# A recurrent and attention block on eight cores: second pair's output tiles in the last pair, another order of loads, a weight bank freed sooner, idle matmuls

## Chip, cores and metric

The program runs on the 8 cores of one Trainium2 chip. The time is that of the device, in microseconds, from start to end of the slowest core. Each core is given a window of 512 tokens that ends with its own block of 128, runs the recurrence over the window and everything behind it for the last 256 or 128 tokens, and 64 tokens of each core are kept. The weights are the same for all, and every core streams all of them from HBM.

## The reference

Model width 1024, sequence 512, fp32. Cut to what matters:

```python
x = x + gated_deltanet_mixer(rms_norm(x, a_norm), ...)       # 8 heads, dk 128, dv 256
k_band, v_band = shared_kv(x, kv_norm, w_kv, k_gain)
x = x + swa_sink_mixer(rms_norm(x, b_norm), ...)             # windowed attention, 32 heads
x = x + 0.5 * swiglu_ffn(...)                                # feed-forward 0
x = x + pool_mixer(...)
x = x + 0.5 * swiglu_ffn(...)                                # 1
x = x + 0.5 * swiglu_ffn(...)                                # 2
x = x + conformer_conv(...)
x = x + 0.5 * swiglu_ffn(...)                                # 3
return rmsnorm(x, final_g)

# inside gated_deltanet_mixer, after projection, short convolution and silu:
lower = where(strict, beta * (k @ k.T) * decay, 0)           # 64 x 64 in each chunk and head
sol = triangular_solve(lower, [v * beta, k * beta * exp(g)])
v_new = u - w @ S ; o = q_dec @ S + (q @ k.T * decay) @ v_new
S = S * g_last + k_dec.T @ v_new
out = (rms_norm(o) * silu(z)) @ w_out                        # 2048 -> 1024, added to x
```

## The kernel before, in words

Part A is the recurrent layer. Its 8 heads run as four pairs i = 0 to 3 (`A_PAIRS`), each a turn of `pe_a`, `act_a`, `dve_a` and `gp_a`. Weights come as 1 MB tiles through a ring `w_raw` of five slots (`W_RING`), in the order of the string `TILES`. An I tile is a tile of the input projection: `round_tile` (ACT, L556) makes its high part, `split_tile` (DVE, L561) its low part, and TensorE multiplies it in 16 filling pieces of three terms each (L844 to L846), which `pe_filler` deals out between the recurrence's own products by calls `fill(n)`. An F tile ("fed") is an output tile of an earlier pair, multiplied in raw fp32 by `out_product` (L576) from `att`, in pieces too: `pe_fed` gives 8 blocks d to two tiles, each block two pieces, and `add_fed` (DVE, L624) adds a block to `xT`. Blocks alternate between two banks, so block d waits until the add of block d-2 is done (`fed_free`). An O tile is an output tile of the last pair itself (`pe_tile`, and `add_chunks` at L590 for its adds).

A pair's inverse of the 64 x 64 triangles is built by levels. In pairs 1 and 2 the rows up to 16 are solved by substitution on VectorE (`by_rows`, L1423 to L1470) and TensorE has only the products of level 4 on (A4 at L941, X4 at L948); in the last pair (`by_levels`) levels 1 to 4 are TensorE products too: A_l (L941), VectorE's masking U_l (L1403), X_l (L948), VectorE's subtraction and transposition T_l (L1411, L1397). Level 5 and 6 follow (L958 to L988), then the product called `nw` (L995) and a loop over chunks c (L1003 to L1026). The call `held_adds(n)` in VectorE's code puts the add of block n at that place. Before, pair 1 multiplies pair 0's output tiles, pair 2 those of pair 1, and the last pair those of pair 2 (8 blocks), then its own two.

Part T is the keys and values of the shared attention, one tile `IN_KV` (`act_keys`, `dve_keys`, `pe_keys`), then attention B in 8 steps, feed-forward 0, pool, feed-forward 1 and 2, convolution (two pointwise products around a depthwise one) and feed-forward 3. All stream weights into two rings: `in_raw`, three slots of 2 MB in two halves (`IN_RAW`), with `high_in` (ACT, L1989) and `low_in` (DVE, L1995) for each half, and `out_raw`, four slots of 1 MB (`OUT_RAW`), with `high_out` (L2009) and `low_out` (L2013). An input tile is 24 products on TensorE (L2043 to L2045), an output tile 12 (L2060). A feed-forward part has 11 input and 11 output tiles; an output tile is multiplied after the hidden block (`hid`) that it takes.

The order of all loads is that of SP's instructions, made in `load_order()`: a list `use` in the order of use, sorted by when the ring's slot is left by its tile before (L305). DMA issues of SP are in that order, each behind the wait for its slot. The order inside each other engine is the order in which its functions are written. `in_hi` of the first tile shares its bank with part A's weights, so `high_in` waits at n = 0 for `a_multiplied`, the last tile of A. `pe_b` is B's loop; behind step 7 it has 20 idle matmuls (`pe_warm`) and the products of the last hidden blocks.

## Time and profile before

| what | value |
|---|---|
| time, three runs | 1200.75, 1200.26, 1199.3 us; median 1200.26 |
| profiled execution | 1210.91 us, its span 1208.9 us (core 6) |
| spans of cores 0 to 7 | 1175.5, 1192.3, 1196.7, 1179.7, 1193.4, 1188.9, 1208.9, 1195.5 us |
| granted clock of cores 0 to 7 | 0.962, 0.956, 0.952, 0.960, 0.957, 0.956, 0.932, 0.934 |
| busy on core 6 | TensorE 90%, VectorE 68%, ScalarE 56% of the span |
| moved | 226.86 MB, mean 188 GB/s |
| pairs of A (core 6) | third about 276 to 392 us, last about 392 to 475 |
| ends of feed-forward 0, 1, 2, 3 | 767.1, 896.9, 1013.8, 1203.0 us |

The profile is one execution, read on its slowest core. Times in its rows are from the start of the span. In a timeline the first column is the start, the second the time until the end of the last instruction of the row, then engine, line of the kernel, operation, output and inputs, form and count. A square bracket at the end is idle time of the engine ahead of the row and what ended it ("issue": nothing that the profile shows). One fp32 product of `out_product` stands as two records in the trace, so a piece of two products is x4. PE, DVE, ACT and SP are TensorE, VectorE, ScalarE and SyncE.

### The profile page before, as it was taken

Reading aid. Unit: us, or ns where it says so; the run is one execution under the profiler, and the core shown is the slowest. Engines: PE = TensorE matmul, PEld = TensorE weight load, DVE = VectorE, ACT = ScalarE, POOL = GpSimd, SP = SyncE. Lnnn points to the kernel's source line nnn. Section 1 sums busy time; section 2 is a strip of 40 time slices with the busy share of each in tenths; the row PEclk is TensorE's granted clock in tenths of the full one; section 3 lists DMA queues with packets and bytes.
Section 4 is the critical chain, followed back from the end, with each engine's and each line's share of the span. In section 5 each row is a group of like instructions: output and inputs, shape, how many; then the busy total and the mean of one; then the engine's idle time right before and its main releaser. Section 6 shows DMA issues by size and latency. Waiting matters only on the chain.

```text
span 1208.9 us, 17068 instructions; the slowest of 8 cores (1175.5 to 1208.9 us)
## 1 busy us (share of the span) xinstructions
PE 1085.7 (90%) x6725; PEld 904.7 (75%) x6725; DVE 819.8 (68%) x1325; ACT 676.2 (56%) x978; POOL 44.4 (4%) x101
## 2 busy tenths in 40 slices
PE   7989989899989878969988998899969977999996
PEld 6768879788878767747877886778757865798885
DVE  4769567446845643759864875588749865885976
ACT  4664274237324602747763764387549865783764
POOL 4000000000000000101001000000000000000000
PEclk9989998788889989989998998899979998999999
DMA  8324142323313350499844999679989996805993
GB/s 223 102 73 140 37 104 75 100 71 105 102 39 105 123 159 1 120 285 257 283 173 124 317 312 317 227 223 316 316 293 292 314 300 243 276 1 197 312 323 125
DMA packets 128914, 226.86 MB, mean 188 GB/s; under 512 B 7393, under 2 KB 68299, under 8 KB 128835
## 3 DMA queue, kind: packets, MB, share of 16 engines
q1 hardware_dynamic: 125423, 214.69, 55.9%
q0 software_dynamic: 2880, 9.93, 3.6%
q10 hardware_dynamic: 532, 1.15, 0.3%
q8 instruction: 54, 0.88, 0.3%
q14 instruction: 25, 0.20, 0.0%
HBM read 225.14 MB, written 0.61 MB: 187 GB/s over the span
## 4 chain that ended last, share of the span: by engine, by line
PE 59%; DVE 11%; issue 11%; DMA 8%; ACT 5%; SPq 5%; POOL 0%; DVEq 0%; POOLq 0%; ACTq 0%
PE ps L2060 8%; PE ps L576 6%; PE ps L2043 5%; PE ps L2045 5%; PE ps L2044 5%; PE ps L844 4%; PE ps L846 4%; PE ps L845 4%; DMA out_raw<-in_ffn_w_out_dram 4%; PE ps L2152 2%; DVE xT L2766 2%; SPq L1963 2%; SPq L1969 1%; DVE out_lo L2013 1%; DVE w_lo L561 1%
## 5 line engine op out<-in xcount | busy, mean ns | idle before, releaser
L1995 DVE TENSOR_TENSOR in_lo<-in_raw,in_hi 128x2048 fp32r<-128x2048 f32 x114 | 258.6, 2288 | 79.6 <-ACT in_hi L1989 79.5
L1989 ACT ACTIVATE in_hi<-in_raw 128x2048 fp32r<-128x2048 f32 x114 | 216.3, 1919 | 100.5 <-DMA in_raw<-in_ffn_w_in_dram 67.1
L2043 PE MATMUL ps<-in_hi,s_hi 128*128 128x512 f32 x448 | 178.3, 398 | 10.9 <-DVE in_lo L1995 6.7
L2045 PE MATMUL ps<-in_hi,s_lo 128*128 128x512 f32 x448 | 174.8, 390 | 0.0
L2044 PE MATMUL ps<-in_lo,s_hi 128*128 128x512 f32 x448 | 174.6, 390 | 0.0
L844 PE MATMUL ps<-h_hi,w_hi 128*128 128x512 f32 (+2 forms) x368 | 146.0, 397 | 12.9 <-DVE w_lo L561 10.1
L2013 DVE TENSOR_TENSOR out_lo<-out_raw,out_hi 128x2048 fp32r<-128x2048 f32 x55 | 125.6, 2286 | 40.0 <-ACT out_hi L2009 39.9
L846 PE MATMUL ps<-h_hi,w_lo 128*128 128x512 f32 (+2 forms) x368 | 129.6, 352 | 0.0
L845 PE MATMUL ps<-h_lo,w_hi 128*128 128x512 f32 (+2 forms) x368 | 129.5, 352 | 0.0
L2009 ACT ACTIVATE out_hi<-out_raw 128x2048 fp32r<-128x2048 f32 x55 | 104.5, 1906 | 33.8 <-DMA out_raw<-in_ffn_w_out_dram 33.8
L2043 PEld LDWEIGHTS ps<-in_hi,s_hi 128*128 128x128 f32 x448 | 84.2, 188 | 36.5 <-issue 15.6
L2060 PE MATMUL ps<-out_hi,hid_hi 128*128 128x512 f32 x208 | 76.2, 441 | 36.4 <-DVE out_lo L2013 32.7
L2045 PEld LDWEIGHTS ps<-in_hi,s_lo 128*128 128x128 f32 x448 | 84.1, 188 | 18.0
L2044 PEld LDWEIGHTS ps<-in_lo,s_hi 128*128 128x128 f32 x448 | 84.2, 188 | 16.4
L844 PEld LDWEIGHTS ps<-h_hi,w_hi 128*128 128x128 f32 x368 | 74.2, 202 | 24.3 <-DVE w_lo L561 11.3
L845 PEld LDWEIGHTS ps<-h_lo,w_hi 128*128 128x128 f32 x368 | 74.4, 202 | 8.6
L846 PEld LDWEIGHTS ps<-h_hi,w_lo 128*128 128x128 f32 x368 | 74.1, 201 | 8.3
L576 PE MATMUL ps<-att,w_raw 128*128 128x256 f32 x256 | 74.2, 430 | 3.1 <-issue 3.1
L2060 PEld LDWEIGHTS ps<-out_hi,hid_hi 128*128 128x128 f32 x208 | 40.6, 208 | 47.4 <-issue 36.2
L2060 PE MATMUL ps<-out_lo,hid_hi 128*128 128x512 f32 x208 | 72.4, 423 | 0.0
L2060 PE MATMUL ps<-out_hi,hid_lo 128*128 128x512 f32 x208 | 71.4, 418 | 0.0
L576 PEld LDWEIGHTS ps<-att,w_raw 128*128 128x128 f32 x256 | 51.4, 216 | 10.0 <-issue 3.5
(372 smaller groups left out, 1710.0 us busy)
## 6 DMA issues: line engine op xcount, KB each, us to landing
in_raw<-in_ffn_w_in_dram SPq DMA_DIRECT2D x176, 512.0 KB, 10.4
out_raw<-in_ffn_w_out_dram SPq DMA_DIRECT2D x44, 1024.0 KB, 13.9
w_raw<-in_a_w_in_dram SPq DMA_DIRECT2D x24, 1024.0 KB, 7.1
in_raw<-in_b_w_in_dram SPq DMA_DIRECT2D x32, 512.0 KB, 10.3
w_raw<-in_a_w_out_dram SPq DMA_DIRECT2D x8, 1024.0 KB, 5.7
out_raw<-in_b_w_out_dram SPq DMA_DIRECT2D x8, 1024.0 KB, 9.4
in_raw<-in_conv_w_pw_dram SPq DMA_DIRECT2D x16, 512.0 KB, 10.7
bias<-rel_scratch POOLq DMA_DIRECT2D x8, 512.0 KB, 10.3
```

The costliest lines, as they stand in the source:

```text
L576: ins = nc.tensor.matmul(dst, w_raw[:, raw_slot(t), k * D + n * P:k * D + n * P + P], att[:, 2 * a + k], start=k == 0, stop=k == 1)
L844: nc.tensor.matmul(dst, wh[:, w], h_hi[:, k, r], start=k == 0, stop=False)
L845: nc.tensor.matmul(dst, wh[:, w], h_lo[:, k, r], start=False, stop=False)
L846: ins = nc.tensor.matmul(dst, wl[:, w], h_hi[:, k, r], start=False, stop=k == KC - 1)
L1989: nc.scalar.activation(in_half(in_hi[:, n % 2], half, is_wide(n)), in_half(in_raw[:, n % IN_RAW], half, is_wide(n)), ACT.Copy).then_inc(in ...
L1995: nc.vector.tensor_tensor(in_half(in_lo[:, n % IN_RAW], half, is_wide(n)), in_half(in_raw[:, n % IN_RAW], half, is_wide(n)), in_half(in_hi ...
L2009: nc.scalar.activation(out_high_part(o), out_raw[:, o % OUT_RAW], ACT.Copy).then_inc(out_high, 1)
L2013: nc.vector.tensor_tensor(out_lo[:, o % OUT_RAW], out_raw[:, o % OUT_RAW], out_high_part(o).bitcast(F32), ALU.subtract).then_inc(out_low, 1)
L2043: nc.tensor.matmul(dst, high(k), chunk(w_high, k), start=k == 0, stop=False)
L2044: nc.tensor.matmul(dst, high(k), chunk(w_low, k), start=False, stop=False)
L2045: ins = nc.tensor.matmul(dst, low(k), chunk(w_high, k), start=False, stop=k == KC - 1)
L2060: return nc.tensor.matmul(ps[:, 6 + half], h, w[:, k, HALVES[half]], start=first and k == term == 0, stop=last and (k, term) == (1, 2))
```

## The change

Five edits. (1) `TILES` is built from `PAIR_TILES`: pair 2 has no F tiles, the last pair has four. Pair 1's output tiles (source 0 of pair 1's fed blocks is still pair 0) are multiplied in the last pair, with pair 2's, in 16 blocks. `att` gets a slot for even and odd pairs, `fed_pair` is true for pair 1 alone, and `middle_pair` (pairs 1 and 2) keeps what `fed_pair` stood for besides. Pair 2 has `fill(20)` where its fed pieces were. Numbers of `fill` in pair 0 and the last pair change; in the last pair two blocks a level are held, and VectorE adds one ahead of X_l and one behind T_l. `split_tile` of pair 2's third and fourth tile moves into the substitution; `rounded(4)` and `take(0)` on ACT move. (2) 16 idle matmuls stand ahead of the O tiles, behind a wait for all fed blocks. (3) `high_in` of the first tile waits for tile `T_END - 3` only, the keys' tile is rounded and split between the adds of the last output tiles. (4) `load_order()` sorts two kinds of tile later. (5) `pe_b` has more idle matmuls at its end.

```diff
-FED_BODY = "IIFFIIII"
-TILES = "IIII" + "IIIIII" + FED_BODY * (A_PAIRS - 2) + "IIFFOO"
+PAIR_TILES = ("IIIIII", "IIFFIIII", "IIIIII", "IIFFFFOO")
+TILES = "IIII" + "".join(PAIR_TILES)
...
-    order = sorted(use, key=lambda u: (place.get((u[0], u[1] - ring[u[0]]), -1), place[u]))
+    after = {("in", n0 + k): ("out", o - OUT_RAW) for n0, o in ((IN_FF[1], OUT_POOL), (IN_FF[2], OUT_FF[2] - 1), (IN_PW1, OUT_PW2 - 1))
+             for k in range(IN_RAW)}
+    after.update({("out", k): ("in", k) for k in range(1, OUT_RAW)})
+
+    def free(u):
+        return max(place.get((u[0], u[1] - ring[u[0]]), -1), place[after[u]] if u in after else -1)
+
+    order = sorted(use, key=lambda u: (free(u), place[u]))
...
         def pe_fed(pe, i, d):
-            t = a_tile(6 + d // 4, i - 1)
+            source, part = (0, d) if fed_pair(i) else (1 + d // 8, d % 8)
+            t = a_tile(6 + part // 4, source)
...
-            if fed:
+            if fed_pair(i):
...
+            elif middle:
+                fill(20)
...
-            ahead = 1 if last_pair(i) else 2
+            ahead = 2
...
-                fill(ahead if last_pair(i) else 2 if fed else 51)
+                fill(5 if last_pair(i) and l == 1 else ahead if last_pair(i) else 2 if middle else 49)
...
+                pe.wait_ge(fed_free, 4 * fed_before(T_END))
+                for _ in range(16):
+                    nc.tensor.matmul(ps[:, 0, 0:P], ident[:], ident[:], start=True, stop=True)
...
+                    held_adds(2 * l - 2)
...
-                    held_adds(l - 2)
+                    held_adds(2 * l - 1)
...
-                    if fed and s == 10:
+                    if middle and s == (10 if fed else 4):
                         split(2)
...
+                    if i == 2 and s == 10:
+                        split(3)
...
-                add_chunks(dve, t, range(0, 8))
-                add_chunks(dve, t + 1, range(8))
+                add_chunks(dve, t, range(0, 4))
+                low_in(dve, IN_KV, (0,))
+                add_chunks(dve, t, range(4, 8))
+                add_chunks(dve, t + 1, range(0, 1))
+                low_in(dve, IN_KV, (1,))
+                add_chunks(dve, t + 1, range(1, 8))
...
-                a_multiplied(act)
+                multiplied(act, T_END - 3 if n == 0 else T_END - 1)
...
+                if j > B_STEPS:
+                    pe_warm(pe, 8, 0)
...
+                if j == B_STEPS + 2:
+                    pe_warm(pe, 16, 0)
```

TensorE in levels 1 and 2 of the last pair, before (L576 fed piece, L941 A_l, L948 X_l, L932 transposes):

```order
L576 MATMUL ps<-att,w_raw 128x256 x2
L948 MATMUL ps<-b_wide 32x32 x32
L576 MATMUL ps<-att,w_raw 128x256 x2
L941 MATMUL ps<-b_wide,lower_T 32x32 x32
L576 MATMUL ps<-att,w_raw 128x256 x2
L948 MATMUL ps<-b_wide 32x32 x32
L932 MATMUL ps<-ident,qkv 128x128 x8
L576 MATMUL ps<-att,w_raw 128x256 x2
L941 MATMUL ps<-b_wide,lower_T 32x32 x32
```

and with the change (L581, L957, L964 and L948 are the same four):

```order
L581 MATMUL ps<-att,w_raw 128x256 x8
L957 MATMUL ps<-b_wide,lower_T 32x32 x32
L581 MATMUL ps<-att,w_raw 128x256 x4
L964 MATMUL ps<-b_wide 32x32 x32
L581 MATMUL ps<-att,w_raw 128x256 x4
L957 MATMUL ps<-b_wide,lower_T 32x32 x32
L581 MATMUL ps<-att,w_raw 128x256 x4
L964 MATMUL ps<-b_wide 32x32 x32
L948 MATMUL ps<-ident,qkv 128x128 x8
```

Ahead of A1 four pieces now stand where one stood, and between the level's products four matmuls (two pieces) for two.

VectorE in the same levels, before (L1411 and L1397 T_l, L1366 and L1367 the work on keys, L1403 U_l, L624 the add of a block):

```order
L1411 TENSOR_TENSOR b_wide<-b_wide,ps 128x256
L1397 STREAM_TRANSPOSE b_wide<-b_wide 128x256
L1366 TENSOR_TENSOR expg<-ps,gate_beta_exp 128x512
L1367 TENSOR_TENSOR k_dec<-ps,gate_k_decay 128x512
L1403 TENSOR_TENSOR b_wide<-ps,block_mask 128x256
L1366 TENSOR_TENSOR expg<-ps,gate_beta_exp 128x512
L1367 TENSOR_TENSOR k_dec<-ps,gate_k_decay 128x512
L1411 TENSOR_TENSOR b_wide<-b_wide,ps 128x256
L1397 STREAM_TRANSPOSE b_wide<-b_wide 128x256
L624 TENSOR_TENSOR xT<-xT,ps 128x2x256
L1403 TENSOR_TENSOR b_wide<-ps,block_mask 128x256
```

and with the change (L1431, L1416, L1385, L1386, L1422 and L634):

```order
L1431 TENSOR_TENSOR b_wide<-b_wide,ps 128x256
L1416 STREAM_TRANSPOSE b_wide<-b_wide 128x256
L1385 TENSOR_TENSOR expg<-ps,gate_beta_exp 128x512
L1386 TENSOR_TENSOR k_dec<-ps,gate_k_decay 128x512
L634 TENSOR_TENSOR xT<-xT,ps 128x2x256
L1422 TENSOR_TENSOR b_wide<-ps,block_mask 128x256
L1385 TENSOR_TENSOR expg<-ps,gate_beta_exp 128x512
L1386 TENSOR_TENSOR k_dec<-ps,gate_k_decay 128x512
L634 TENSOR_TENSOR xT<-xT,ps 128x2x256
L1431 TENSOR_TENSOR b_wide<-b_wide,ps 128x256
L1416 STREAM_TRANSPOSE b_wide<-b_wide 128x256
L634 TENSOR_TENSOR xT<-xT,ps 128x2x256
```

An add now stands on both sides of each T_l, behind the level's other work.

SP's loads at the end of feed-forward 0, before (x4 is one input tile in four DMAs):

```order
L1979 DMA out_raw<-in_ffn_w_out_dram 128x2x1024
L1969 DMA in_raw<-in_ffn_w_in_dram 128x4x256 x4
L1979 DMA out_raw<-in_ffn_w_out_dram 128x2x1024
L1963 DMA in_raw<-in_ffn_w_in_dram 128x2x512 x4
L1979 DMA out_raw<-in_ffn_w_out_dram 128x2x1024
L1963 DMA in_raw<-in_ffn_w_in_dram 128x2x512 x4
L1979 DMA out_raw<-in_ffn_w_out_dram 128x2x1024
L1963 DMA in_raw<-in_ffn_w_in_dram 128x2x512 x4
L1979 DMA out_raw<-in_pool_w_dram 128x8x256
L1979 DMA out_raw<-in_ffn_w_out_dram 128x2x1024 x4
```

and with the change:

```order
L2005 DMA out_raw<-in_ffn_w_out_dram 128x2x1024
L1989 DMA in_raw<-in_ffn_w_in_dram 128x2x512 x4
L2005 DMA out_raw<-in_ffn_w_out_dram 128x2x1024
L1989 DMA in_raw<-in_ffn_w_in_dram 128x2x512 x4
L2005 DMA out_raw<-in_ffn_w_out_dram 128x2x1024
L1995 DMA in_raw<-in_ffn_w_in_dram 128x4x256 x4
L2005 DMA out_raw<-in_ffn_w_out_dram 128x2x1024 x3
L2005 DMA out_raw<-in_pool_w_dram 128x8x256
L1989 DMA in_raw<-in_ffn_w_in_dram 128x2x512 x12
L2005 DMA out_raw<-in_ffn_w_out_dram 128x2x1024 x4
```

The last three output tiles now follow each other, with the pool's tile, and the following part's three input tiles come behind them. The same holds at the ends of feed-forward 1 and 2; in B the order now is in3, in4, out1, in5, out2, in6, out3, where out1 to out3 came ahead of in3.

## Rows read from the trace of the kernel before

**Rows 1.** Page, part 4: chain that ended last, by engine, shares of the span.

```profile
PE 59%; DVE 11%; issue 11%; DMA 8%; ACT 5%; SPq 5%; POOL 0%; DVEq 0%; POOLq 0%; ACTq 0%
```

**Rows 2.** Windows, core 6: us, busy (count) by engine, PEclk, DMA share, GB/s.

```profile
276.00:392.00 116.00, 110.50 (x776) 95.98 (x775) 75.52 (x164) 51.71 (x89) 1.05 (x2) 0.89 0.29 91
392.00:475.00 83.00, 68.06 (x945) 56.59 (x944) 39.82 (x76) 31.40 (x64) 0.00 (x0) 0.94 0.34 103
770.00:800.00 30.00, 28.74 (x176) 24.14 (x175) 19.61 (x29) 14.76 (x25) 0.54 (x1) 1.00 0.37 125
900.00:910.00 10.00, 8.74 (x41) 6.84 (x40) 6.81 (x11) 10.00 (x20) 0.54 (x1) 1.00 0.41 130
910.00:985.00 75.00, 73.33 (x330) 59.84 (x328) 63.80 (x39) 68.02 (x91) 0.00 (x0) 1.00 0.99 313
```

**Rows 3.** Timeline of PE, third pair: start, us, what, [idle before <-releaser].

```profile
301.60 1.23 PE L576 MATMUL ps<-att,w_raw 128*128 128x256 f32 x4
...
303.06 1.23 PE L576 MATMUL ps<-att,w_raw 128*128 128x256 f32 x4
...
325.76 0.43 PE L941 MATMUL ps<-b_wide,lower_T 32*32 32x32 f32 x25
```

**Rows 4.** Timeline of DVE, third pair: add, split_tile, end of the substitution.

```profile
310.13 0.69 DVE L624 TENSOR_TENSOR xT<-xT,ps 128x512 f32<-128x512 f32 x1 [0.85 <-PE ps L576]
...
316.55 2.28 DVE L561 TENSOR_TENSOR w_lo<-w_raw,w_hi 128x2048 fp32r<-128x2048 f32 x1
...
323.89 0.45 DVE L1458 STREAM_TRANSPOSE b_wide<-b_wide 128x256 f32<-128x256 f32 x1
```

**Rows 5.** Waits of PE, third and last pair: us in total, times, longest.

```profile
PE ps L844 <- DVE w_lo L561: 5.0, 2, 3.0
...
PE ps L1019 <- ACT v_new L1241: 1.9, 2, 1.3
```

**Rows 6.** Timeline of PE, levels 1 to 5 of the last pair.

```profile
417.09 0.75 PE L941 MATMUL ps<-b_wide,lower_T 32*32 32x32 f32 x64 [2.46 <-DVE b_wide L1397]
417.78 2.03 PE L576 MATMUL ps<-att,w_raw 128*128 128x256 f32 x4
...
433.09 0.42 PE L941 MATMUL ps<-b_wide,lower_T 32*32 32x32 f32 x11 [4.01 <-issue]
...
440.45 1.13 PE L576 MATMUL ps<-att,w_raw 128*128 128x256 f32 x4
...
443.26 0.80 PE L958 MATMUL ps<-b_wide,lower_T 32*32 32x32 f32 x32
```

**Rows 7.** Timeline of DVE, last pair: the add of a fed pair.

```profile
427.47 0.65 DVE L624 TENSOR_TENSOR xT<-xT,ps 128x512 f32<-128x512 f32 x1
```

**Rows 8.** Timeline of DVE, own output tiles of the last pair.

```profile
478.23 0.42 DVE L590 TENSOR_TENSOR xT<-xT,ps 128x256 f32<-128x256 f32 x1 [1.28 <-PE ps L576]
```

**Rows 9.** Timeline of ACT, keys.

```profile
490.93 1.91 ACT L1989 ACTIVATE in_hi<-in_raw 128x2048 fp32r<-128x2048 f32 x1 [16.36 <-PE ps L576]
```

**Rows 10.** Timeline of PE, start of B.

```profile
531.40 0.69 PE L2305 MATMUL ps<-ident,xT 128*128 128x128 f32 x2 [9.36 <-DVE xT L2439]
```

**Rows 11.** Timeline of SP, loads at the start of B.

```profile
509.93 27.32 SPq L1969 DMA_DIRECT2D in_raw<-in_b_w_in_dram  x12
```

**Rows 12.** Waits of PE, 735 to 1014: us in total, times, longest.

```profile
PE ps L2060 <- DVE out_lo L2013: 30.9, 6, 6.9
```

**Rows 13.** Chain in order of time, 735 to 775: start, us, what.

```profile
738.94 17.70 DMA out_raw<-in_ffn_w_out_dram
```

**Rows 14.** Timeline of PE, last hidden block of the first and fourth part.

```profile
739.92 0.66 PE L2085 MATMUL ps<-ident,hid 128*128 128x128 f32 x4
...
1188.14 0.66 PE L2085 MATMUL ps<-ident,hid 128*128 128x128 f32 x4
```

**Rows 15.** Timeline of DVE, last addition of the first and fourth part.

```profile
766.37 0.69 DVE L2115 SCALAR_TENSOR_TENSOR x_tok<-ps,x_tok 128x512 f32<-128x512 f32 x1 [1.71 <-PE ps L2060]
...
1202.32 0.69 DVE L2115 SCALAR_TENSOR_TENSOR x_tok<-ps,x_tok 128x512 f32<-128x512 f32 x1 [0.69 <-PE ps L2060]
```

More of the change, by code:

```diff
@@ L850, in parts @@
                 if i is not None and last_pair(i):
-                    for d in range(8):
+                    for d in range(16):
                         yield from pe_fed(pe, i, d)
@@ L890, in pe_a @@
             pb = lambda b, c: ps[:, b, c * P:c * P + P]
-            k0, fed, first = a_tile(0, i), fed_pair(i), i == 0
+            k0, middle, first = a_tile(0, i), middle_pair(i), i == 0
             if not first:
-                fill = pe_filler(pe, range(k0, k0 + (4 if last_pair(i) else 8)), i)
+                fill = pe_filler(pe, range(k0, k0 + 2 if last_pair(i) else pair_tiles(i + 1)), i)
                 fill(20 if last_pair(i) else 4)
@@ L902, in pe_a @@
                 a_pe.done(f"ss{c}", mm(ps[:, (6, 7, 4, 5)[c], rows], ones[:], square[:, c, rows], start=True, stop=True))
[L903 removed]
+            fill(8 if last_pair(i) else 14)
             for a in heads:
@@ L913, in pe_a @@
                 a_pe.done(f"qk{a}", ins)
-            fill(6 if first else 2)
+            fill(2)
             for a in heads:
@@ L973, in pe_a @@
                 turn_values(1)
-            fill(ahead + (1 if last_pair(i) else 0))
+            fill(ahead)
             a_dve.wait(pe, "U5", turn)
@@ L983, in pe_a @@
             a_pe.done("A6", ins)
-            fill(ahead)
+            fill(1 if last_pair(i) else ahead)
             a_dve.wait(pe, "P6", turn)
@@ L1088, in act_a @@
             fn = nc.scalar.activation
-            last, fed, first = last_pair(i), fed_pair(i), i == 0
+            last, middle, first = last_pair(i), middle_pair(i), i == 0
             def take_z(c):
@@ L1197, in act_a @@
                 rounded(3)
+                take(0)
             else:
@@ L1225, in act_a @@
             a_act.done("dg", ins)
-            if fed:
-                take(0)
             for a in heads:
@@ L1230, in act_a @@
                 a_act.done(f"nw{a}", fn(neg_wT[:, a], ps[:, 2 + a], ACT.Copy, scale=-1.0))
-            if fed:
+            if middle:
                 take(1)
-                rounded(4)
             elif first:
@@ L1314, in dve_a @@
             v = nc.vector
-            last, fed = last_pair(i), fed_pair(i)
+            last, middle, fed = last_pair(i), middle_pair(i), fed_pair(i)
             def convolved(c):
@@ L1324, in split @@
                 if not last or k == 1:
-                    split_tile(dve, a_tile(0, i + 1) if k == 6 else pair_tiles(i) + k + (2 if fed and k >= 2 else 0))
+                    split_tile(dve, a_tile(0, i + 1) if k == 6 else a_tile(k, i))
             def held_adds(n):
-                if last and 0 <= n < 8:
+                if last:
                     add_fed(dve, i, n)
```

90 lines of the change are left out of this document (47 added, 43 removed).

## The prediction

> **What bounds the kernel now.** I read the cores first: core 6 sets the profiled execution, with the lowest mean clock of the eight. Then the page: 59% of the chain that ended last lies on TensorE [rows 1]. So the question is where TensorE waits, and the windows by stage and the waits decide [rows 2, 12]. Three kinds of stretch stand out: the third pair (110.50 us busy of 116, clock 0.89), the last pair (68.06 of 83), and the ends of the feed-forward parts, where TensorE waits 30.9 us in six waits for `out_lo`, the low part of an output tile.
>
> The profiled run took 1210.91 us around a span of 1208.9; the median of the runs shown is 1200.26. The surplus is the low clock of core 6 around the third pair. I add up against the profiled span and take the sum off the median.
>
> **Third pair, what leaves.** Sixteen fed pieces leave. A fed piece and the filling piece behind it come every 1.46 us (301.60, 303.06), 1.05 and 0.40 of it [rows 3]. That loop of 16 x 1.455 = 23.3 us paces VectorE, which sits idle before three of the adds, 0.85 us in the row shown and 2.3 in all [rows 4]. Without the loop VectorE's row-by-row substitution sets when level 4 begins. It ends at 324.34 now; seven adds ahead of it go (4.3 in all, an add being 0.69 and the next work starting 0.61 after its start) and 2.3 of waits; one more `split_tile` comes in (2.28) [rows 4]. So it ends at 320.0, and level 4, which began at 325.76 because TensorE was late by 1.3 [rows 3], begins at about 320.1, 5.6 earlier. The `split_tile` of the fourth tile now lies inside that chain, so the wait for `w_lo` behind it (the longest is 3.0) and that for `v_new` (1.3) [rows 5] go, of which I count 1.7 and 1.3; and 2.7 for fill pieces that now are multiplied inside the idle and not at the pair's end. Against it: TensorE has only 22 filling pieces of 0.40 (9 us) for 20 us, so it idles about 11 us, and I charge 1.5 for a half clock behind it. Sum -9.8. Bounds: -5 (only the level 4 gain and a dear clock) and -17 (all the 16 x 1.05 removed). The second pair gets an earlier `take` and `rounded(4)` later: its wait for `v_new` should shrink like the 1.3 of the third [rows 5], and I take -0.9. The first pair's refill counts change nothing, since level 4 there waits for VectorE.
>
> **Last pair, what comes.** It has 32 fed pieces, not 16. At full clock a piece is 0.86 to 1.06; 16 more are 13.8 us of TensorE. But each pair of pieces must now find one of two banks free, and the add that frees it stands in VectorE's order behind the level's own work. From rows: a level is the level's first product 0.75, then VectorE 0.33 + 1.33 (two instructions of the size of the add) + add 0.65 = 2.3, two pieces 1.75, second product 0.8, subtraction and transposition 0.87 + add 0.65 = 1.6, two pieces 1.75 [rows 6, 7]. That is 9.0; level 1 carries 1.1 more. Four levels: 10.1 + 9.0 + 9.2 + 8.9 = 37.2, against 26.2 from 417.09 to 443.26, so +11.0. The stalls inside the old stretch (4.01 in the row shown, released by nothing visible, and one of 1.83) [rows 6] I take as absorbed by the new waits; if they stay, +5.8. From level 5 to `nw` two more pieces and their adds: +4.1. The chunk loop has one add and one pair more per chunk: +2.3, and one filler more ahead of level 1: +1.0. Sum +18.4; bounds +3 (new pieces fall wholly into the 15 us of idle) and +40 (pieces at half clock).
>
> Here the clock has to be weighed. The first fed piece of the last pair took 2.03 for its four records behind an idle time of 2.46, against 1.13 later [rows 6]: the lower of the two clock levels, and then the full one. The Trainium skill, in TensorE: Matmul & The Clock Gate, "A second HAM failure mode: psum-queue depth-cycling", says that TensorE pausing briefly between groups of matmuls makes the clock swing. By that rule the new waits would hold most fed pieces at half clock. I leave the sum at the full level, since rows from 440 on show full speed with the same pattern of pauses, and give the rule a case of its own.
>
> **Own output tiles.** 16 idle matmuls stand ahead. At full clock the adds come every 0.86; the second came at 478.23 after 1.28 of waiting [rows 8], so half speed cost some 1.85 over the first pieces. The idle matmuls run in the 3.1 of idle before the tiles and delay them by 0.5: -1.4.
>
> **Keys.** `in_hi` for the keys waited 16.36 for TensorE's last output product [rows 9]; its two halves, the splits and the hi/lo of the keys then ran from 490.93 to 495.70. They now lie beside the products: -3.0 (bounds -2 and -4.4). The loads start at the last F tile, about 440 and not 414.66, and are in before they are wanted.
>
> **Start of B.** TensorE waited 9.36 us for `xT` L2439 [rows 10], behind an `in_lo` that waited for ACT and so for the load of `in3`. `in3` was issued at 509.93 [rows 11] behind four output tiles that had the queue from 491.37. They now stand behind it: -9.4 (bounds -11.5 with the half clock behind it, -5.7 if `in3` is merely sooner).
>
> **End of B.** Warm matmuls ahead of the last products (twice 8, then 16): `hidden_out` ran there at half clock, 5.1 against 2.7 us. I take -2, nearest to one of the two products at full clock (bounds -4.8 for both, +6 where the 32 only delay).
>
> **Feed-forward ends.** In the first, from the last input tile's end (739.92) to the end of the last addition (767.06) it is 27.1 us. In the fourth, with no following tiles in the queue, it is 1188.14 to 1203.01: 14.9 [rows 14, 15]. The second and third have 26.5 and 28.4. SP puts the next part's tiles (2 MB, 6.65 us each) between the last output tiles; the chain shows 17.70 us of DMA in front of the last [rows 13]. The change puts the three output tiles first. By the differences to 14.9, less 1 each for the following part's splits between: -11.2, -10.6, -12.5.
>
> But the DMA engines are a limit too. From 910 to 985 the DMA share is 0.99 at 313 GB/s, and between the second and third parts it is idle only 5.9 us of the ten from 900 [rows 2]. A third part that begins 10.6 earlier can get its loads at most 5.9 earlier, and TensorE is then held by them. So -5.9 for the second. After the first (share 0.37 from 770 to 800) and the third (convolution) there is slack. Sum -29.6; bounds -18 (half of the difference in each) and -36. The Trainium skill, in DMA: Bandwidth & Descriptors, "Specifications", has about 358 GB/s per core as the limit of HBM. With that the third part's 34.6 MB would take 97 us, the cap would not bind and the sum would be 4.7 us lower. The trace has 311 to 313 wherever the share is 1, so the cap stands.
>
> **Sum.** -0.9 - 9.8 + 18.4 - 1.4 - 3.0 - 9.4 - 2.0 - 29.6 = -37.7. 1200.3 - 37.7 = 1162.6, about 1163 us.
>
> **Rivals.**
> *Dear last pair.* Every fed pair behind an add and most of it at half clock: 28 pieces x 0.9 (2.03 less 1.13) = +25, so 1188. For it: the row of 2.03; against: the full speed from 440 on. This is also what the skill's rule would bring. Chance 0.12.
> *Slower.* The load order gives nothing. If the following part's first tile is late by what the output tiles gain (same bytes, share 1.0), TensorE waits at its head and not at the former end. The pairs then give +6, keys and B -8, and with the stalls kept and the last pair at half clock +12 to +25: 1205 to 1225. It decides once the ends give back over 30 of 29 + 9; against it, 0.37 of share behind the first part and none in the convolution. Chance 0.07.
> *Cheap last pair.* The new pieces fill idle and VectorE keeps up: +5 for +18.4, and 1150, with the second end uncapped 1145. Chance 0.20.
> *Warm matmuls only delay.* They wait for nothing useful and shift the path: +6 in B, +1.5 ahead of the output tiles, so 1172. Chance 0.08.
> *It does not do what it says.* SP's order is built by a sort over when slots come free; the built order has the three output loads in a row, so I give this 0.01.
> My forecast has 0.52.
>
> **Numbers.** 1163 us, range 1143 to 1190. About 0.2% is what a measurement of this kernel can tell from no change. Faster by more 0.91, within 0.02, slower 0.07.
>
> **What would show it.** Third pair shorter by about 10 us, with about 11 us of TensorE idle ahead of level 4 and a lower clock behind. Last pair about 101 us from 83, with TensorE waiting for `fed_free` adds (L624 of before). No wait of 9 us at L2305. `out_lo` waits of the three ends near zero, ends of 15 to 17 us. A third feed-forward part in which TensorE waits for `in_lo`. I am wrong if the ends keep over 20 us, or if the last pair grows by less than 8 or more than 30.

## The result, and the profile after

The changed kernel took 1210.54 us where the kernel before took 1199.3 to 1200.75; the ratio of the comparable runs is 1.0094, interval 1.0064 to 1.0123. It is slower by about 1%, and the forecast was 1163. Measured again in a later series, the ratio was 1.0067 (1.0028 to 1.0107). In some executions of any of these kernels a die runs at a lower clock and the time is some per cent longer; ratios leave these out.

The page of the changed kernel (core 0 is now the slowest), its span and its chain, as [rows 1] of before:

```profile
span 1208.8 us, 17259 instructions; the slowest of 8 cores (1189.4 to 1208.8 us)
...
PE 54%; DVE 15%; DMA 11%; issue 10%; ACT 6%; SPq 3%; POOL 0%; DVEq 0%; POOLq 0%; ACTq 0%
```

TensorE's share of the chain fell from 59 to 54%, VectorE's rose from 11 to 15% and that of DMA from 8 to 11%. The longest waits of TensorE over the whole span (engine, line, releaser: us in total, times, longest):

```profile
PE ps L581 <- DVE xT L634: 18.8, 11, 2.8
PE ps L2069 <- DVE in_lo L2021: 18.2, 11, 6.5
...
PE ps L1767 <- DVE w_lo L1841: 10.4, 1, 10.4
PE ps L2343 <- ACT xT L2419: 7.2, 2, 5.8
PE ps L2086 <- DVE out_lo L2039: 7.2, 4, 1.8
```

The wait for `out_lo`, 30.9 us for three ends in [rows 12], is down to 7.2 for the whole kernel. What stands in its place: 18.8 us before fed pieces, for VectorE's add of an earlier block; 18.2 for the low part of input tiles, against 6.7 before; 10.4 in one wait in the setup that did not exist; 7.2 in B, where 9.4 stood before [rows 10]. The windows, with columns as in [rows 2]:

```profile
316.00:408.00 92.00, 87.01 (x659) 74.91 (x650) 51.25 (x88) 43.95 (x79) 1.25 (x2) 0.91 0.24 81
408.00:470.00 62.00, 43.20 (x730) 32.76 (x730) 20.89 (x40) 2.49 (x6) 0.00 (x0) 0.79 0.40 120
...
895.00:1006.00 111.00, 101.19 (x466) 82.89 (x465) 85.65 (x63) 88.72 (x120) 0.55 (x1) 0.97 0.98 312
1006.00:1043.00 37.00, 30.46 (x135) 23.58 (x134) 22.61 (x29) 19.09 (x23) 0.54 (x1) 0.91 0.98 322
```

The last pair's 62 us from A1 to `nw` have a clock of 0.79 and 43.20 us of TensorE. From 895 to 1043 the DMA engines hardly rest (0.98).

To see where time went I cut each core's trace at the same instructions and took means over the eight cores. The two columns "before" and "after" are from profiles of both kernels in one series of runs (b_again and a_again below); the last column is the forecast's term. `nw` and A1 to A4 are the products named above, and a feed-forward part ends with its last addition.

| stretch | before | after | change | forecast |
|---|---|---|---|---|
| start to A4 of the first pair | 111.0 | 121.3 | +10.3 | 0 |
| to A4 of the second | 94.3 | 94.7 | +0.4 | -0.9 |
| to A4 of the third | 103.8 | 100.8 | -3.0 | } -9.8 |
| to A1 of the last | 91.3 | 90.7 | -0.6 | } |
| A1 to `nw` of the last | 36.0 | 60.9 | +24.9 | +16.1 |
| to its own output tiles | 22.5 | 25.9 | +3.4 | +2.3 |
| own output tiles | 15.2 | 14.0 | -1.2 | -1.4 |
| keys | 17.4 | 13.2 | -4.2 | -3.0 |
| B | 140.6 | 134.9 | -5.7 | -11.4 |
| feed-forward 0 | 114.3 | 107.1 | -7.2 | -11.2 |
| pool, feed-forward 1 | 129.0 | 117.1 | -11.9 | -10.6 |
| feed-forward 2 | 117.1 | 110.2 | -6.9 | -7.8 |
| convolution | 86.8 | 95.7 | +8.9 | 0 |
| feed-forward 3 | 101.1 | 101.8 | +0.7 | 0 |
| last norm and store | 5.9 | 5.9 | 0 | 0 |
| sum | 1186.3 | 1194.2 | +7.9 | -37.7 |

Three stretches carry the miss: the start, the last pair and the convolution, with the third pair and B behind them. What each is shows in its rows. The first profiles of the two kernels, cut in the same way, agree (start +9.1, A1 to `nw` +26.8, convolution +8.3, sum +8.1) but for B, which is 140.5 and 138.0 there: B differs by some 3 us between profiles of one kernel.

**Start.** ScalarE's first rounding in the changed kernel (timeline of ACT), and in the kernel before (b_again):

```profile
31.81 1.06 ACT L1793 ACTIVATE w_hi<-w_raw 128x1024 fp32r<-128x1024 f32 x1 [17.37 <-DMA w_raw<-in_a_w_in_dram]
```

```profile
16.19 1.06 ACT L1767 ACTIVATE w_hi<-w_raw 128x1024 fp32r<-128x1024 f32 x1 [2.33 <-DMA w_raw<-in_a_w_in_dram]
```

It waits 17.37 us for a load, against 2.33. The ring's slots are shifted by two, so the first tile now lies in slot 2, and the two setup lines read that slot; the wait ahead of the first of them still names slot 0, in which the fourth tile lands.

**Last pair.** TensorE in levels 1 and 2 (timeline; x8 is one block, L957 is A2, L964 are X1 and X2):

```profile
412.49 0.75 PE L964 MATMUL ps<-b_wide 32*32 32x32 f32 x64
416.01 2.63 PE L581 MATMUL ps<-att,w_raw 128*128 128x256 f32 x8 [2.77 <-DVE xT L634]
418.57 1.08 PE L957 MATMUL ps<-b_wide,lower_T 32*32 32x32 f32 x64
422.07 3.75 PE L581 MATMUL ps<-att,w_raw 128*128 128x256 f32 x8 [2.42 <-DVE xT L634]
425.76 1.08 PE L964 MATMUL ps<-b_wide 32*32 32x32 f32 x64
```

VectorE at the same place (L1431 and L1416 are T1, L634 the add, L1422 is U2):

```profile
413.29 0.42 DVE L1431 TENSOR_TENSOR b_wide<-b_wide,ps 128x256 f32<-128x256 f32 x1 [2.78 <-PE ps L964]
413.74 0.45 DVE L1416 STREAM_TRANSPOSE b_wide<-b_wide 128x256 f32<-128x256 f32 x1
414.11 0.65 DVE L1385 TENSOR_TENSOR expg<-ps,gate_beta_exp 128x512 f32<-128x512 f32 x1
414.69 0.67 DVE L1386 TENSOR_TENSOR k_dec<-ps,gate_k_decay 128x512 f32<-128x512 f32 x1
415.29 0.67 DVE L634 TENSOR_TENSOR xT<-xT,ps 128x512 f32<-128x512 f32 x1
419.72 0.42 DVE L1422 TENSOR_TENSOR b_wide<-ps,block_mask 128x256 f32<-128x256 f32 x1 [3.76 <-PE ps L957]
```

Read them together: X1 ends at 413.24, VectorE works off T1, the keys' two instructions and the add until 415.96, and at 416.01 TensorE starts the block that waited for this add. A2 follows at 418.57, and only then can U2 begin, after 3.76 of idle. Each engine stands while the other works. A block that takes 1.99 at full clock (f_lag below) takes 2.63 and 3.75 here.

### The profile page after: what moved, and what is told of

Read it like the earlier page. It is cut to its first block, busy times and chain, and to the rows that moved or that the text cites. A ratio compares the mean times of both kernels' runs of the same rounds, so it can differ in the third digit from the quotient of the medians.

```text
span 1208.8 us, 17259 instructions; the slowest of 8 cores (1189.4 to 1208.8 us)
## 1 busy us (share of the span) xinstructions
PE 1087.4 (90%) x6821; PEld 908.1 (75%) x6821; DVE 817.8 (68%) x1325; ACT 675.6 (56%) x978; POOL 44.8 (4%) x101
## 4 chain that ended last, share of the span: by engine, by line
PE 54%; DVE 15%; DMA 11%; issue 10%; ACT 6%; SPq 3%; POOL 0%; DVEq 0%; POOLq 0%; ACTq 0%
PE ps L2086 8%; DMA in_raw<-in_ffn_w_in_dram 5%; PE ps L2069 5%; PE ps L2071 5%; PE ps L2070 5%; PE ps L581 4%; PE ps L858 4%; PE ps L860 3%; PE ps L859 3%; PE ps L2178 2%; DVE xT L2793 2%; DMA in_raw<-in_b_w_in_dram 2%; DVE w_lo L566 1%; DVE in_lo L2021 1%; SPq L1995 1%
## 5 line engine op out<-in xcount | busy, mean ns | idle before, releaser
L2069 PE MATMUL ps<-in_hi,s_hi 128*128 128x512 f32 x448 | 180.2, 402 | 22.6 <-DVE in_lo L2021 18.2
L858 PE MATMUL ps<-h_hi,w_hi 128*128 128x512 f32 (+2 forms) x368 | 140.4, 381 | 14.6 <-DVE w_lo L566 11.8
L581 PE MATMUL ps<-att,w_raw 128*128 128x256 f32 x256 | 72.1, 428 | 21.3 <-DVE xT L634 18.8
L2086 PE MATMUL ps<-out_hi,hid_hi 128*128 128x512 f32 x208 | 70.3, 412 | 8.5 <-DVE out_lo L2039 7.2
L581 PEld LDWEIGHTS ps<-att,w_raw 128*128 128x128 f32 x256 | 51.7, 211 | 30.5 <-DVE xT L634 13.9
L2086 PE MATMUL ps<-out_lo,hid_hi 128*128 128x512 f32 x208 | 66.9, 395 | 0.0
L2086 PE MATMUL ps<-out_hi,hid_lo 128*128 128x512 f32 x208 | 66.6, 393 | 0.0
L1310 DVE SCALAR_TENSOR_TENSOR qkv<-conv_in,cols,qkv 128x512 f32<-128x512 f32 (+1 forms) x96 | 58.8, 677 | 0.0
```

What stands on the lines that cost most here:

```text
L581: ins = nc.tensor.matmul(dst, w_raw[:, raw_slot(t), k * D + n * P:k * D + n * P + P], att[:, i % 2, 2 * a + k], start=k == 0, stop=k == 1)
L858: nc.tensor.matmul(dst, wh[:, w], h_hi[:, k, r], start=k == 0, stop=False)
L2069: nc.tensor.matmul(dst, high(k), chunk(w_high, k), start=k == 0, stop=False)
L2086: return nc.tensor.matmul(ps[:, 6 + half], h, w[:, k, HALVES[half]], start=first and k == term == 0, stop=last and (k, term) == (1, 2))
```

## Experiments: the parts alone

Each kernel below is the one before or the changed one with a part of the diff; ratios are to the kernel before, on the same chip and in the same series.

**x_fix**, the changed kernel with one wait altered:

```diff
             def rounded(part):
-                act.wait_ge(raw_loaded[0], 16)
+                act.wait_ge(raw_loaded[raw_slot(0)], 16)
```

> The changed kernel, with one wait altered: ScalarE's first rounding waits for the load of the slot that holds the first tile (slot 2), not for slot 0, which now holds the fourth tile. Theory 1: the changed kernel starts late because of this wait. Level 4 of the first pair begins at 112 us (mean of cores 120.7 with the change, 111.6 before), and the whole is 9 us shorter, about 1201 to 1203 us, ratio to before 1.001. Theory 2: the late start is a matter of the loads themselves (order on the queues): the wait changes nothing, the time stays about 1211.

> The changed kernel with the first rounding waiting for its own slot's load, nothing else; again, since the first look at it fell in an hour of low clock. Theory 1: start 9 to 11 us shorter than in the changed kernel, last pair unchanged at 61 us; ratio to before 0.998 to 1.001.

The first series gave no ratio that can be used; the second, with the same kernel (x_fix2), 1.0147 (1.0109 to 1.0185). The start is 109.9 and 109.8 us, against 121.3 in the changed kernel: 11.4 us from this one wait. The rounding now waits as little as before (timeline of ACT, x_fix2):

```profile
16.30 1.06 ACT L1793 ACTIVATE w_hi<-w_raw 128x1024 fp32r<-128x1024 f32 x1 [2.14 <-DMA w_raw<-in_a_w_in_dram]
```

So theory 1 holds for the start, and A1 to `nw` stayed at 60.6. The whole did not follow: 1.0147 lies above the 0.998 to 1.001 of its theory. These two series ran at a lower clock in the feed-forward parts (below).

**p_load**, **p_pair** and **p_rest2** are the kernel before with a part of the diff alone. p_load has its new order of loads:

```diff
-    order = sorted(use, key=lambda u: (place.get((u[0], u[1] - ring[u[0]]), -1), place[u]))
+    def free(u):
+        return max(place.get((u[0], u[1] - ring[u[0]]), -1), place[after[u]] if u in after else -1)
+
+    order = sorted(use, key=lambda u: (free(u), place[u]))
```

p_pair has everything that concerns the pairs (`PAIR_TILES`, the shifted slots, `att` for two pairs, the fills, the held adds), with the wait for slot 0 as in the changed kernel. p_rest2 has the keys' tiles rounded earlier and their low parts between the adds, and the idle matmuls; its slots are shifted too, with the wait of x_fix. The shift belongs to this part: without it (p_rest, which gave no time) the keys' high part would be written over a slot of `w_raw` that products of an own output tile still read.

```diff
-                a_multiplied(act)
+                multiplied(act, T_END - 3 if n == 0 else T_END - 1)
...
+                if j > B_STEPS:
+                    pe_warm(pe, 8, 0)
```

> The kernel before with the new order of loads alone. Theory 1 (stage times of the changed kernel carry over): B 3 us shorter, feed-forward 0 by 7, 1 by 12, 2 by 6, convolution longer by 8, feed-forward 3 by 1: together about -19, so 1181, ratio 0.984. Theory 2 (my forecast of these stages): start of B -9.4, ends -29.6, so 1161, ratio 0.968; the loss in B and in the convolution would then belong to the other parts of the change. Theory 3: the loads gain nothing alone: 1200.

> The kernel before with the pair part alone (output tiles of the second pair in the last, ring slots, fills, held adds, with the first wait on the wrong slot). Theory 1: +9 at the start, -1 second pair, -5.5 third, +27 to the product nw of the last, +3 in its chunk loop: +32 us, 1232, ratio 1.027. Theory 2 (my forecast): -0.9 - 9.8 + 18.4 = +8, so 1208, if the extra length of the last pair came from loads or idle matmuls elsewhere.

> The kernel before with the keys' bank freed sooner (for which the ring's slots are shifted by two, with the first rounding waiting for its own slot), and the idle matmuls; pairs and loads as before. Theory 1: start 0, own output tiles -1.7, keys -4.1, end of B -1: 6 to 7 us shorter, ratio 0.9945. Theory 2: the idle matmuls only delay (+3 in B): ratio 0.998.

p_pair: 1.0324 (1.0251 to 1.0398), with start 120.8 and 60.4 from A1 to `nw`. Theory 1: the long last pair belongs to the pair part itself. p_rest2: 0.9942 (0.9911 to 0.9973), own tiles 14.0 for 15.2, keys 13.2 for 17.4: theory 1 (B 138.0 for 140.6, which is within what B differs by itself). p_load: 0.9998 (0.9963 to 1.0033): theory 3. Its stretches explain it only with a profile of the kernel before from the same series, and that was missing. So both kernels were run again together.

> The kernel before, unchanged, for a profile on the chip and in the hour of the runs beside it. Theory 1: where the granted clock of the feed-forward parts falls to 0.81 of full, as it did in the runs of the parts alone (0.86 to 0.89 as a mean of these parts, against 0.95 to 1.00 in the profiles of before and after), TensorE has less idle time at the ends of these parts: the waits for out_lo fall from 33 us to under 15 while the parts stay 115, 128 and 116 us long. Theory 2: the waits are the same 33 us and the parts are longer by what the clock takes.

> The changed kernel, unchanged, beside the same chip's runs of before. Theory 1: ratio 1.009 where the feed-forward parts run at full clock (as first measured), and 1.02 to 1.03 where the clock falls to 0.81 there, because then the order of loads returns nothing. Theory 2: the ratio does not depend on it and stays 1.009.

This series had full clock in feed-forward 3 (1.00) and 0.94 to 1.00 in the other feed-forward parts, and gave the table above; a_again's 1.0067 is what both of its theories say of full clock. p_load's series had not: its feed-forward 0, 1, 2, 3 took 114.2, 126.5, 113.8, 108.9 us at a mean clock of 0.86 to 0.89, and p_pair's, with the old order of loads, 112.6, 127.0, 115.6, 109.7 at 0.86 to 0.88. With TensorE that slow the old order has little left to gain: behind B p_pair waits 6.7 us for `out_lo`, b_again 34.3. Feed-forward 0, 1 and 2 keep their length with the old order (114.3, 129.0, 117.1 in b_again, 112.6, 127.0, 115.6 in p_pair), and with the new one they give back most of the gain (107.1, 117.1, 110.2 in a_again, 113.1, 125.8, 112.7 in x_fix2). So a load order is worth what TensorE outruns the loads by, and x_fix2's whole stayed long mostly by this (17 us in these three parts). How often such series come is not known; of the four with experiments, two ran so. The first theory of b_again (fewer waits at the same length) is what p_pair shows, and b_again itself could not, as its clock was full.

**l_nopw** and **l_pw2** are p_load with another end of feed-forward 2. l_nopw leaves the convolution's tiles where they were,

```diff
-    after = {("in", n0 + k): ("out", o - OUT_RAW) for n0, o in ((IN_FF[1], OUT_POOL), (IN_FF[2], OUT_FF[2] - 1), (IN_PW1, OUT_PW2 - 1))
+    after = {("in", n0 + k): ("out", o - OUT_RAW) for n0, o in ((IN_FF[1], OUT_POOL), (IN_FF[2], OUT_FF[2] - 1))
```

and l_pw2 puts two of its output tiles later:

```diff
     after.update({("out", k): ("in", k) for k in range(1, OUT_RAW)})
+    after.update({("out", OUT_PW2 + k): ("in", IN_PW1) for k in (2, 3)})
```

> The kernel before with the new order of loads, but the old order at the end of feed-forward 2 (the convolution's first tiles). Theory 1: the convolution loses its +4 to +8 us against the new order and feed-forward 2 gives back up to 6: convolution 87 us, feed-forward 2 116 at full clock, so 0 to 5 us shorter than the new order everywhere; ratio to before 0.980 at full clock in the feed-forward parts, 0.996 at the lower. Theory 2: the convolution's loss comes from the other ends and stays 91 or more.

> The kernel before with the new order of loads, and the convolution's fourth input tile loaded ahead of the last two of its four output tiles. Theory 1 (the convolution grows because its fourth input tile lands late behind four output tiles that nobody needs yet): the wait of 5 to 6 us for in_lo ahead of that tile shrinks under 1, the convolution is 88 to 90 us against 95.7 with the new order, feed-forward 2 stays at 110; ratio 0.978. Theory 2 (it grows because feed-forward 2's output tiles have pushed all of its tiles back by 13 us, the fourth in any order): convolution 94 or more, ratio 0.983.

l_nopw: 0.9875 (0.9809 to 0.994); feed-forward 2 took 124.2 and the convolution 87.1. The convolution's loss went, as theory 1 says, but feed-forward 2 took 7 us more than the 117.1 of before: together 211.3, against 205.9 in the changed kernel and 203.9 before. So feed-forward 2, and with it the ratio, is worse than theory 1. l_pw2: 0.9882 (0.9825 to 0.9938), convolution 97.9: theory 1 is refuted as stated, and theory 2 has the length but not the reason, as the rows show. In the changed kernel the convolution's fourth input tile waits,

```profile
1037.06 0.77 PE L2069 MATMUL ps<-in_hi,s_hi 128*128 128x512 f32 x1 [5.30 <-DVE in_lo L2021]
```

and starts 31.5 us into the convolution (25.8 before; means over the cores). In l_pw2 it starts at 26.4, so the tile is no longer late, and yet the depthwise part starts at 44.0 for 42.8. A wait is now found further on, on ScalarE (timeline of l_pw2; `sg` is the gate that the depthwise part needs):

```profile
1017.33 1.91 ACT L1997 ACTIVATE in_hi<-in_raw 128x2048 fp32r<-128x2048 f32 x1 [5.58 <-DMA in_raw<-in_ffn_w_in_dram]
1019.89 1.91 ACT L1997 ACTIVATE in_hi<-in_raw 128x2048 fp32r<-128x2048 f32 x1 [0.66 <-DMA in_raw<-in_ffn_w_in_dram]
1021.71 0.37 ACT L2734 ACTIVATE sg<-ps 128x256 f32<-128x256 f32 x1
```

The rounding of feed-forward 3's first tile waits 5.58 us for its load, and the gate stands behind it in ScalarE's order. SP's issues in the changed kernel show how tightly the loads follow each other:

```profile
986.03 21.41 SPq L1995 DMA_DIRECT2D in_raw<-in_conv_w_pw_dram  x12
1007.49 4.55 SPq L2005 DMA_DIRECT2D out_raw<-in_conv_w_pw_dram  x4
1017.87 10.07 SPq L1995 DMA_DIRECT2D in_raw<-in_conv_w_pw_dram  x4
```

From 895 to 1043 the DMA share is 0.98. A tile moved forward moves another back.

## Experiments: the last pair, and the stream

**f_lag**, the changed kernel with the wait of x_fix and one block fewer ahead of level 1:

```diff
-                fill(5 if last_pair(i) and l == 1 else ahead if last_pair(i) else 2 if middle else 49)
+                fill(3 if last_pair(i) and l == 1 else ahead if last_pair(i) else 2 if middle else 49)
...
-            fill(3 if last_pair(i) else 6)
+            fill(5 if last_pair(i) else 6)
```

> The changed kernel with the first wait on its own slot, and one block of the last pair's fed pieces fewer ahead of level 1 (fill(3) for fill(5); the missing block comes at the end). The adds stay where they are, so each block now finds its bank freed one step earlier. Theory 1 (the last pair is long because product and add of the same step stand in one chain, and the clock falls in the waits): the waits of L581 for the add go from 19 us to under 5, the stretch from A1 to nw from 61 to 40 us, the start 9 us shorter; whole about 1178, ratio 0.981. Theory 2 (the extra length is TensorE's own time for 32 pieces and the half clock): the waits go but the stretch stays over 52; ratio 0.99. Theory 3 (VectorE's adds are too many for the stretch): waits stay.

0.9796 (0.9678 to 0.9914), 1169.6 to 1181.2 us. The wait for the add in the last pair:

```profile
PE ps L581 <- DVE xT L634: 0.2, 1, 0.2
```

and the same instructions as above (timeline of PE, X1, a block, A2, a block, X2):

```profile
400.60 0.75 PE L964 MATMUL ps<-b_wide 32*32 32x32 f32 x64
401.28 1.99 PE L581 MATMUL ps<-att,w_raw 128*128 128x256 f32 x8
403.21 0.75 PE L957 MATMUL ps<-b_wide,lower_T 32*32 32x32 f32 x64
404.12 1.99 PE L581 MATMUL ps<-att,w_raw 128*128 128x256 f32 x8 [0.16 <-DVE xT L634]
406.05 0.75 PE L964 MATMUL ps<-b_wide 32*32 32x32 f32 x64
```

A1 to `nw` takes 32.5 us, not 60.9. By level (means over the cores): before 5.0, 6.4, 11.0, 4.2 and 9.4 from A5 to `nw`; the changed kernel 12.0, 11.2, 10.0, 10.7 and 17.8 (its first profile, 61.7 in all); f_lag 5.6, 6.3, 6.1, 5.2 and 9.3. It is even less than the 36.0 of before, although 22 pieces stand there in place of 14. In level 3 the kernel before has an idle time that the profile puts down to nothing (timeline of PE, b_again),

```profile
417.42 0.42 PE L941 MATMUL ps<-b_wide,lower_T 32*32 32x32 f32 x11 [4.83 <-issue]
```

and f_lag has none such there. From A1 to the own output tiles f_lag is as long as before, 58.7 for 58.5 us, with 16 pieces more in the pair. Theory 1, and by more than its 40. Theories 2 and 3 fall: from A1 to `nw` the adds are as many, the pieces are as many, and both now lie beside each other. The clock of the stretch rose from 0.83 to 0.98; at 0.83 some 21 us of 61 were at the lower level, which costs 10 us at the most, so at least 18 of the 28 us are the chain itself. No run here holds the clock and keeps the chain, so the split within that bound stays open.

**f_all** and **r_all**, the best of each: f_all is f_lag with the line of l_pw2 added, r_all is p_rest2 with l_pw2's order of loads, that is, without the pair part:

> f_lag and l_pw2 together: the whole change with the first wait mended, one block fewer ahead, and the fourth convolution tile earlier. Theory 1: the gains add: 5 to 7 us under f_lag, 1172, ratio 0.976. Theory 2: later stages take back what the earlier give: as f_lag.

> The kernel before with everything but the pair part: new order of loads as in l_pw2, keys' bank, idle matmuls, first wait on its own slot. Theory 1: l_pw2 and p_rest2 add: -22 - 6 = 1172, ratio 0.975; the pair part is then worth nothing or less even when mended (f_all against this one). Theory 2: the mended pair part gains 5 or more: r_all is slower than f_all by that.

f_all 0.9753 (0.9712 to 0.9794), 1170.6 us median: the shortest median of this study. r_all 0.9879 (0.9784 to 0.9973). By stretches (mean of cores) it is 1155.0 against 1165.8. Up to the own output tiles, where the two kernels differ, that is 5.7 us: 2.2 at the start, 5.6 in the third pair and 1.9 from A1 to `nw`, less 3.4 in the chunk loop and 0.6 in the second pair. The other 5 us lie behind it, where they do the same; 3.9 of them are in B, which took 144.2 and 151.9 us on two cores of r_all with a mean clock under 0.95. So the pair part, mended, is worth some 6 us, which theory 2 of r_all allows. That the start gains by the fills of the first pair is likely and not shown alone. Against f_lag, f_all is 1.6 us shorter by stretches, which their intervals do not part.

**d_less**, fewer bytes with the same instructions. The kernel is f_lag without half of the bytes of each output tile from the fifth of B to the end of feed-forward 2 (the pool's tile excepted); ScalarE and VectorE split the other half twice, so the output is another:

```diff
+                    if OUT_RAW <= t < OUT_PW2 and t != OUT_POOL:
+                        dst, src = dst[:, 0:1], src[:, 0:1]
...
+                src = src[:, 0:TILE // 2].unsqueeze(1).to_broadcast([P, 2, TILE // 2])
```

> f_lag with half the bytes of each output tile of B and of feed-forward 0 to 2 (the second half of each of these tiles isn't loaded: ScalarE copies the first half twice, and the low parts are zero, so the output is another; the engines' instructions keep their number and size). The stream of loads gets shorter by 1 MB in 6. Theory 1 (the new order only moves the wait, because the stream as a whole is at its limit from the start of B and from the end of feed-forward 0 to the convolution's last tile): B 4 to 7 us shorter than f_lag's 137, the convolution back to 87 from 94.9, feed-forward 1 and 2 together 5 us or more shorter. Theory 2 (the loss in the convolution comes from the order of ScalarE's instructions or from the clock): convolution 93 or more; B unchanged.

**d_nowarm**, f_lag without the idle matmuls that the change adds:

```diff
-                for _ in range(16):
-                    nc.tensor.matmul(ps[:, 0, 0:P], ident[:], ident[:], start=True, stop=True)
...
-                if j > B_STEPS:
-                    pe_warm(pe, 8, 0)
...
-                if j == B_STEPS + 2:
-                    pe_warm(pe, 16, 0)
```

> f_lag without the idle matmuls ahead of the last pair's own output tiles and without the added ones at the end of B. Theory 1 (they keep the clock up where it would fall): output tiles 15.0 to 15.7 us and not 14.0, B 1 to 2.5 us longer; ratio 0.003 above f_lag's. Theory 2 (they cost what they give): B and the whole within 0.5 us of f_lag.

Both ran in a series of low clock, so they are read against each other and x_fix2. d_less 0.979 (0.9765 to 0.9815), d_nowarm 0.992 (0.9893 to 0.9946). With fewer bytes feed-forward 0, 1 and 2 take 110.2, 120.9, 107.2 for the 113.8, 125.7, 112.1 of d_nowarm, but their clock is higher too (0.92 for 0.88). In feed-forward 0 and 1 that alone could do it, since f_lag with all its bytes took 107.5 and 118.6 at 1.00 and 0.97. In feed-forward 2 it could not: f_lag took 110.7 at 0.96, which is 3.5 more than d_less at the lower clock. So the stream's limit is shown for feed-forward 2, as theory 1 says; for 0 and 1 it is likely and not shown. For B the gain (133.6 for 136.4, and for 135.2 in x_fix2) is under theory 1's 4 to 7 and within what B differs by itself. For the convolution theory 1 fails in this form: it stays at 91.5 (91.7, 92.0). Its own tiles and those behind it kept their bytes, and its depthwise part starts 37.5 us in, for 38.7 in x_fix2 and d_nowarm and 34.5 before. What holds it may be near it, the tiles of the convolution and of feed-forward 3 in ScalarE's order; no run here took those away. Without the idle matmuls the own output tiles take 16.0 us for 14.2 in x_fix2, longer on every core: they gained 1.8 there, theory 1 of d_nowarm. At the end of B the difference (136.4 for 135.2) is too small to be told.

## Why the prediction was wrong, by its own steps

From -37.7 to +7.9 it is 45.6 us. The steps that failed are the two terms put at nothing, the start (10.3) and the convolution (8.9), and four terms of wrong size: the last pair up to `nw` (8.8), the third pair (6.2), B (5.7) and the first feed-forward end (4.0).

**First pair, "change nothing": failed, +10.3.** The forecast looked at the fills and not at the ring's new slots. That the tile moved to slot 2 and the wait did not stands in the kernel. x_fix shows it: 11.4 us, and without it the start is 1.1 shorter than before.

**Third pair, -9.8: mis-sized, measured -3.6.** The mechanism was as said. In the changed kernel the third pair has two idle times ahead of level 4 (timeline of PE),

```profile
304.31 0.39 PE L858 MATMUL ps<-h_hi,w_hi 128*128 128x260 f32 x1 [3.49 <-DVE w_lo L566]
...
315.67 1.07 PE L957 MATMUL ps<-b_wide,lower_T 32*32 32x32 f32 x64 [5.98 <-DVE b_wide L1480]
```

9.5 us for the 11 forecast, and TensorE ran at half clock from 316 to 322. But the term was worked out on core 6, whose fed pieces came every 1.46 us [rows 3], and core 6 ran at a clock of 0.81 there; on core 0, at full clock, they came every 1.22 (windows of before, core 6 and core 0):

```profile
290.00:310.00 20.00, 20.00 (x125) 18.89 (x124) 17.03 (x48) 16.42 (x32) 0.00 (x0) 0.81 0.23 77
```

```profile
290.00:310.00 20.00, 20.00 (x176) 17.96 (x175) 18.56 (x75) 8.14 (x12) 0.00 (x0) 1.00 0.30 92
```

From A4 of the second pair to A1 of the last, core 6 went from 207.0 us to 188.5, and core 7, at the same low clock, alike; the other six, without that loss, went from 194.6 to 193.1 in the first profiles, and all eight from 195.1 to 191.5 in b_again and a_again. So about 12 of the 18 us by which core 6 got shorter were its clock in one execution, and not the change.

**Last pair, levels, +11.0, and to `nw`, +4.1 and +1.0: mis-sized, +24.9 for 16.1.** The chain of product, masking, add, product was recognised and every block did wait for an add. The forecast summed it to 37.2 us for four levels; they took 43.9 (12.0, 11.2, 10.0, 10.7). Two pieces were counted 1.75 and take 1.93 at full clock from their start to the next product (f_lag), some 0.05 was left out at each change of engine, and the clock fell in the waits. The forecast kept to full clock because of the pieces from 440 on; a piece a little earlier had been as slow as the one of 2.03 (timeline of PE, before):

```profile
433.44 2.07 PE L576 MATMUL ps<-att,w_raw 128*128 128x256 f32 x4
```

In the changed kernel the clock from 408 to 470 is 0.79. The Trainium skill, TensorE: Matmul & The Clock Gate, "A second HAM failure mode: psum-queue depth-cycling", says that brief pauses between groups of matmuls make the clock swing; the forecast weighed this and set it aside, and the 0.79 agrees with it. The idle times of the old stretch were taken as absorbed, and they are gone. The forecast did not see that the wait could be avoided with the same instructions: what f_lag changes is not in it.

**Chunk loop +2.3, own tiles -1.4, keys -3.0:** +3.4, -1.2, -4.2; right in kind, near in size, and p_rest2 shows the last two alone.

**B, -11.4: failed, -5.7 (-2.5 in the first profiles; -2.8 in l_nopw and l_pw2, from the loads alone).** The gain of 9.4 was there. The fourth input tile (`in3`) starts 26.8 us into B before and 16.4 after. But the fifth and sixth start at 38.9 and 53.0 before, and at 28.4 and 49.1 after: 10.6 gained, 6.7 given back two tiles on, where ScalarE now waits for a load (timeline of ACT, after):

```profile
564.16 1.91 ACT L2015 ACTIVATE in_hi<-in_raw 128x2048 fp32r<-128x2048 f32 x1 [5.45 <-DMA in_raw<-in_b_w_in_dram]
```

The forecast did not ask what is late next. In B the changed kernel's loads ran at a share of 0.95 with 266 GB/s (after, 520 to 560), so the lower rate was no slack.

**Ends, -29.6: -26.0 there, and +8.9 in the convolution that the forecast had at 0.** The three output tiles in a row did what was said: `out_lo` waits fell to 7.2. The cap for the third part was the right thought, applied once. The same thought was due for the convolution; "after the third (convolution) there is slack" is the step that failed. The convolution computes long, but its first 40 us want tiles.

**The rivals.** The slower side came in, and 1210.54 lies in the 1205 to 1225 of "Slower", but not for its reasons. It said that the following tiles would be late by what the output tiles gain; that was so for 9 of 26 us and for half of B, and not for the rest. By its own terms it comes to 1210 to 1223. "Dear last pair" had the mechanism and a price of +25 over the forecast, measured +8.8. Neither had the start. "Warm matmuls only delay" comes to 1173.5 by its own terms, not 1172; the own output tiles got shorter by them. With the first wait and the order of one block mended, the kernel is at 1167 to 1181 us (f_lag and f_all), nearer to the forecast of 1163, but by terms that offset each other: A1 to `nw` is 3.5 shorter than before where +16.1 was forecast, and the third pair, B and the convolution take that back.

## What to carry to other kernels

If a ring's slots are shifted, every wait that names a slot by a number has to be found; the one left behind here cost time without a wrong result, and it showed as a first load that seemed slow. When work of two engines is put in a chain (product, add that frees its bank, next product), give the product the bank that was freed one step earlier: the same instructions, one block later, were worth 28 us here, the clock included. And where the DMA share is near 1, a better order of loads moves the wait; what it gives is known only after the next two tiles, and the next two ScalarE instructions behind them, have been followed.

## What was not expected of the hardware

The same kernels ran in some series with a granted clock of 0.8125 of full in many records of the dense parts, between the two levels of 0.5 and 1; cores 6 and 7 of the first profile of before had it too. A stretch of feed-forward 3 in x_fix2 and in b_again (windows, columns as above):

```profile
1090.00:1180.00 90.00, 89.46 (x376) 75.03 (x375) 65.13 (x48) 50.82 (x45) 0.54 (x1) 0.84 0.88 292
```

```profile
1080.00:1180.00 100.00, 99.12 (x465) 81.66 (x464) 77.46 (x56) 59.51 (x53) 0.54 (x1) 1.00 0.86 284
```

0.84 against 1.00, and feed-forward 3 takes 109 us for 101. In x_fix the records have 0.8125; in the series of b_again, a_again and f_lag all eight cores ran the same dense part and the clock of feed-forward 3 was 1.00. The Trainium skill, TensorE: Matmul & The Clock Gate, "Seeing it yourself", tells of a limit of 13/16 once three cores of a die run dense matmuls, held while the load lasts; the value is there as it says, and that it always comes under this load these series do not bear out. In a series with the lower clock the new load order gained nothing (p_load 0.9998), where its near relatives l_nopw and l_pw2 gained 17 and 13 us by their stretches at full clock; p_load itself was not run there. So a comparison of load orders needs the clock of both profiles beside it.
